# Weight slots of the first group exchanged, and the second group's x rows loaded before the output projection

**Profiler page.** One profiled execution on the slowest core, in us unless ns is written; L12 is line 12 of the kernel. 1 busy time (PEld: TensorE's weight loads), 2 busy tenths in 40 slices (PEclk: granted clock), 3 DMA queues, 4 the chain that ended last, 5 costly groups with the idle time before them and its releaser, 6 DMA issues.

```text
span 3373.3 us, 31005 instructions
## 1 busy us (share of the span) xinstructions
PE 2823.6 (84%) x9134; PEld 1589.5 (47%) x9134; DVE 2492.0 (74%) x5834; ACT 711.8 (21%) x1826; POOL 2122.5 (63%) x2128
## 2 busy tenths in 40 slices
PE   8988998889898887969887789878887777777765
PEld 5866685645454443535544555533443333333320
DVE  1267977789898888778788777767877667777764
ACT  2232211221411112222222111111221211221211
POOL 0045655556776666666677666667667777767775
PEclk9999999999999998989986799989998889989888
DMA  8879999999999999999999999999999999999998
GB/s 303 293 293 357 354 405 403 406 382 406 369 399 410 411 406 405 403 402 396 407 393 409 409 410 410 410 404 396 408 401 398 410 409 409 407 394 408 396 407 317
DMA packets 374296, 1317.05 MB, mean 390 GB/s; under 512 B 37985, under 2 KB 42849, under 8 KB 374113
## 3 DMA queue, kind: packets, MB, share of 16 engines
q0 software_dynamic: 304608, 1108.41, 83.4%
q1 hardware_dynamic: 69520, 206.66, 15.9%
HBM read 1303.64 MB, written 12.26 MB: 390 GB/s over the span
## 4 chain that ended last, share of the span: by engine, by line
POOL 26%; PE 24%; DMA 23%; issue 13%; DVE 13%; ACT 2%; DVEq 0%; POOLq 0%; SPq 0%; ACTq 0%
DMA v_ring_sb<-peer_v,i_all_sb 17%; POOL v_ring_sb L1981 13%; POOL u_ring_sb L1969 13%; PE ps L1282 9%; DVE u_ring_sb L1870 5%; PE ps L1193 4%; DMA u_ring_sb<-peer_u,i_all_sb 3%; PE ps L1229 3%; PE ps L1198 2%; PE ps L958 2%; DVE h_buf_sb L1884 2%; PE ps L976 1%; PE ps L1208 1%; ACT area_sb L1365 1%; DMA v_ring_sb<-peer_v,i_packed_sb 1%
## 5 line engine op out<-in xcount | busy, mean ns | idle before, releaser
L1282 PE MATMUL ps<-v_ring_sb,diag_sb 128*128 128x512 f32 x2712 | 1396.6, 668 | 407.6 <-DMA v_ring_sb<-peer_v,i_all_sb 359.1
L1969 POOL DMA_INDIRECT u_ring_sb<-peer_u,i_all_sb x1024 | 1027.9, 1004 | 734.9 <-DVE u_ring_sb L1870 277.0
L1870 DVE SCALAR_TENSOR_TENSOR u_ring_sb<-u_ring_sb,ps 128x1024 f32<-128x1024 f32 x1056 | 1252.1, 1216 | 243.3 <-DMA u_ring_sb<-peer_u,i_all_sb 209.2
L1981 POOL DMA_INDIRECT v_ring_sb<-peer_v,i_all_sb x1024 | 1026.0, 1002 | 462.8 <-issue 275.3
L1282 PEld LDWEIGHTS ps<-v_ring_sb,diag_sb 128*128 128x128 f32 x2712 | 562.7, 214 | 1152.2 <-issue 639.1
L1884 DVE SCALAR_TENSOR_TENSOR h_buf_sb<-v_ring_sb,c_sb,h_buf_sb 128x1024 f32<-128x1024 f32 x346 | 444.8, 1286 | 269.9 <-DMA v_ring_sb<-peer_v,i_all_sb 247.6
L1501 ACT ACTIVATE diag_sb<-ident_sb,c_sb 128x128 f32<-128x128 f32 x678 | 226.1, 392 | 1396.8 <-DVE c_sb L1880 1372.7
L1193 PE MATMUL ps<-xnT_sb,w_ring_sb 128*128 128x256 f32 (+3 forms) x1280 | 330.1, 411 | 1.7 <-DVE feats_sb L1668 1.7
L1193 PEld LDWEIGHTS ps<-xnT_sb,w_ring_sb 128*128 128x128 f32 x1280 | 234.9, 192 | 100.1 <-issue 28.8
L1229 PE MATMUL ps<-xnT_sb,w_ring_sb 128*128 128x256 f32 (+3 forms) x896 | 221.9, 407 | 5.3 <-DMA w_ring_sb<-w_q 4.5
L1229 PEld LDWEIGHTS ps<-xnT_sb,w_ring_sb 128*128 128x128 f32 x896 | 162.7, 194 | 67.4 <-issue 11.3
(11 more groups left out here) (266 smaller groups left out, 2141.6 us busy)
## 6 DMA issues: line engine op xcount, KB each, us to landing
w_ring_sb<-w_d SPq DMA_DIRECT2D x40, 1536.0 KB, 10.5
w_ring_sb<-w_q SPq DMA_DIRECT2D x14, 2048.0 KB, 19.9
w_ring_sb<-w_b SPq DMA_DIRECT2D x10, 2048.0 KB, 14.9
u_ring_sb<-peer_u,i_all_sb POOLq DMA_INDIRECT x1024, 14.1
v_ring_sb<-peer_v,i_all_sb POOLq DMA_INDIRECT x1024, 14.2
w_ring_sb<-w_out SPq DMA_DIRECT2D x6, 2048.0 KB, 20.8
feats_sb<-x SPq DMA_DIRECT2D x12, 512.0 KB, 10.8
u_ring_sb<-w_d SPq DMA_DIRECT2D x4, 1536.0 KB, 6.5
```

Of the source, the lines that this page charges most:

```text
L1282: last = mm(ps[0:M, half, :], diag[:, n % 2, j, 0:M], v_ring[:, n % 2, j, half * 512:(half + 1) * 512], start=opens, stop=closes)
L1870: V.add(v.scalar_tensor_tensor(u, u, 1.0, n2_cur[:, :], ALU.mult, ALU.mult, accum_out=act4[:, n % 2, j:j + 1]), dots, NB * n + j + 1)
L1969: g.indirect_dma_start(u_ring[:, n % 2, j, :], None, t["peer_u"], index(n, j)).then_inc(u_in[n % 2][j], 16)
L1981: g.indirect_dma_start(v_ring[:, n % 2, j, :], None, t["peer_v"], index(n, j)).then_inc(v_in[n % 2][j], 16)
```

**Starting point.**

- time, median of 3 runs: 3371.41 us (3371.39 to 3371.47)
- profiled execution's span: 3373.3 us
- TensorE busy: 2823.6 us (84%)
- VectorE busy: 2492.0 us (74%)
- GpSimd busy: 2122.5 us (63%)
- DMA: 1317.05 MB, mean 390 GB/s
- gather queue, share of the 16 DMA engines' span: 83.4%
- other data queue (weights, x rows, stores): 15.9%

**Reference program.**

```python
h = x + jnp.sum(gate * proj, axis=2) @ p['w_out']      # three branches, merged by gates
return h + peer(rmsnorm(h, p['norm2_g']), p)
...
q = (xb @ wq).reshape(t, PEER_HEADS, 2, PEER_HALF)     # peer: 8 heads, 2 x 128 keys, top 16
...
a = jax.nn.gelu(jnp.einsum('td,thkd->thk', xb, pu[e]), approximate=False)
return jnp.einsum('thk,thkd->td', g.astype(xb.dtype) * a, pv[e])
```

**Change tried.** The first group's slots are dealt in another order. Its output weights go into slots 0 and 1 (they were in 2 and 3), its first two query weights into slots 2 and 3 (they were in 0 and 1). The first two u batches, which overwrite slots 2 and 3, now wait for those queries. The second group's x rows are loaded, squared and scaled behind the first group's last gate and ahead of `out` in every engine's list; before, these units stood among the last queries. That load now waits for the last gate's projection and no longer for the norm of the first group.

```diff
@@ front_units
     out += [("gate", g, i, j) for i in range(DC) for j in gate_order(i)][1 if g == 0 else 0:]
+    if g == 0:
+        ahead = GROUP_TILES[1]
+        out += [("load_x", t) for t in ahead] + [("square", feed(t)) for t in ahead] + [("scale", feed(t)) for t in ahead]
     out += [("load_hb", t) for t in tiles if not starts_group(t)]
@@ with_first_keys
-    if g + 1 < NG:
+    elif g + 1 < NG:
         tiles = GROUP_TILES[g + 1]
         keys += [[("load_x", x) for x in tiles], [], [("square", feed(x)) for x in tiles], [], [("scale", feed(x)) for x in tiles]]
@@
-FIRST_SLOTS = (4, 5, 2, 3, 0, 1)
+FIRST_SLOTS = (4, 5, 0, 1, 2, 3)
@@ load_x
-                if g:
+                if g == 1:
+                    sp.wait_ge(f_mm, upto("proj", 0, DC - 1, gate_order(DC - 1)[-1]))
+                elif g:
                     sp.wait_ge(n2_ready, GROUP_TILES[g - 1][-1] + 1)
@@ gather_u
-                if n >= 2:
+                if n < 2:
+                    pool.wait_ge(f_mm, upto("query", 0, 4 * n + 3))
+                else:
                     pool.wait_ge(dots, NB * (n - 2) + 2 * half + 2)
```

**Predicted.** The prediction took the stretch from the first group's last gate to its first gathers as bound by latency, not throughput. It summed 4 us lost and 4 to 5 us regained to about -1 us: 3370 us, range 3361 to 3378.

**Effect.** Run time stayed within half a per cent, up by 0.18%.

The changed kernel takes 3376.12 us (median of 21 runs, 3372.30 to 3379.74), the kernel before 3369.61 us beside it (21 runs, 3366.31 to 3374.37). The ratio is 1.0018, with a 95% interval of 1.0012 to 1.0024: about 6 us slower, where about 1 us faster was forecast.

What follows compares the result with a forecast made beforehand.

Steps and rivals of the forecast that it cites:

- the mechanism of the cost: Before the first gathers: VectorE must scale two x tiles before evicting the output projection; transposes, queries and gathers about 4 us later.
- the size of that delay: Serial stretch before the first gathers: second scaling ends near 181, evictions and norm near 184, so about 4 us later.
- The landing of the x rows: Behind the last query weights: DMA engines drain at about 173.7 us, 1 MB more lands near 176.5.
- the return of 4 to 5 us: Second group's transposes and first block: without two scalings there (3.3 us), that block starts within a microsecond of before.
- gathers on DMA queues free of weights: First group's gathers: start 4 us later, but weights asked for some 20 us earlier leave their queues free; no separate size.
- The case that the forecast named for the other side: x rows land near 181, queries start 9 us later, half comes back: 3376 us, over 3378 if nothing; no separate chance.

**Why the prediction was wrong.**

**The main cause.** The changed kernel is 0.18% slower (0.12 to 0.24%) because the scalings of the next group's x rows stand ahead of the residual adds in VectorE's in-order list, so that the serial stretch ahead of the first gathers waits for a load that it does not need. The transposes for the queries came 23.2 us after the start of the output projection instead of 16.2, and the first gather 48.5 us after it instead of 39.6. With the squares and scalings moved behind those transposes, and all else of the change kept, the ratio was 0.9996 (0.9987 to 1.0005), 3367.17 us against 3368.61 us, and the transposes were back at 16.2 us.

**Right: the mechanism of the cost.** The forecast said that VectorE must scale two x tiles before it may add the residual, and that this delays transposes, queries and first gathers. In the trace after, the projection's second half was done at 175.83 us and the adds began at 182.37. The Trainium skill says in "TensorE: Matmul & The Clock Gate", section "Architectural detail: the array is 16× 32×32, not 1× 128×128", that the queues of ScalarE and VectorE are strictly first in, first out; this trace agrees, since VectorE idled 17.31 us ahead of the first scaling, the last 10 of them with the projection's first half done (before the change its add ran 7.2 us after the projection's start).

**Wrong: the size of that delay, forecast as 4 us.** It was 7.0 us at the transposes and 8.9 us at the first gather. Three terms were mis-sized or left out: 1.9 and 1.3 us ahead of the transposes, and 1.9 us behind them.

- The landing of the x rows. The forecast put it 12.5 us after the projection's start: it read a DMA share of 0.74 in the 5 us up to 175 as engines that drain at 173.7 us, and added 1 MB. But a mean share does not say when a load is complete. Before the change the share fell slowly, with 96 GB/s still moved from 174 to 176 us, and the last query weights landed at 176.6 us, 12.6 us after the projection's start: already later than the 12.5 that the forecast gave the rows behind them. In the changed kernel these weights landed 13.1 us after the projection's start and the two tiles of x 14.4 and 15.7 us after it; the first square started with the first of them. With the x loads asked for ahead of the last 2 MB of query weights it started at 8.5 us, and the transposes came 5.9 us sooner: the landing passes one for one into the delay, and 1.9 us of the miss are here (14.4 against 12.5).
- ScalarE's table. After the first square it loads a table for the root (177.44 to 178.72 us), on the path, since the unit that had loaded it ahead of need (at 162.69 us before the change, with TensorE busy) now stands behind the squares. That is 1.3 us that the forecast left out.
- TensorE's clock. It idled 9.21 us for the norm, and its granted clock was 0.50 from 180 to 190 us (1.2 GHz of 2.4) and 0.71 from 190 to 195. Before the change, with 2.19 us idle, it was 0.66 from 180 to 185 and full after that. From the transposes to the first gather the changed kernel takes 25.3 us and the one before 23.4: 1.9 us more, for the same matmuls.

**Wrong: the return of 4 to 5 us.** The second group's transposes no longer waited (their wait was 4.84 us), but its first block waited 5.78 us for VectorE instead of 2.46, because the first batch's dot products, late by the same delay, and a part of the choice of experts behind them stood ahead of its evictions. From the first gather to that block the gap to the kernel before shrank from 8.9 to 5.3 us: 3.5 us returned, which is the two scalings taken out of this place (3.48 us before, 218.51 to 221.99). The forecast had sized these scalings nearly right, at 3.3 us; the rest of its 4 to 5 us had no price of its own but the hope of freer DMA queues, and did not come. So the sum was 8.9 lost and 3.5 regained, 5.3 us after rounding, where the forecast had 4 against 4 to 5; the timed ratio corresponds to 6.1 us (0.0018 of 3369.6).

**Wrong: that gathers on DMA queues free of weights help.** With the slots exchanged alone, the next group's two weight blocks were asked for at 169 and 176 us instead of 191 and 199, and the kernel took 1.0004 of the time before (0.9994 to 1.0013), so that a gain of 2 us is not excluded. The DMA engines moved 2.4 MB more from 150 to 200 us and 2.4 MB less from 200 to 250, and the first gather came at the same time after the projection's start (39.6 us). Idle DMA time ahead of the gathers ends when the choice of experts is done, and filling it gives nothing that this resolution shows.

**Left out: the plan.** The program deals the second group's units to the first group's expert batches by their estimated costs. Taking the scalings out of the first of these batches made it deal 12 later ones anew. With the old lists put back, the changed kernel still took 1.0020 (1.0011 to 1.0029), so this carries no part of the loss that shows.

The case that the forecast named for the other side (x rows at 181 us, queries 9 us later, half of it given back, 3376 us) has the time that was measured, but only in part its reasons. On the time axis of the kernel before, the second tile of x landed near 179.6 us, not 181, and the queries' transposes came 7.0 us later, not 9; the table load and the clock, which it did not name, made up the rest, and 3.5 of 8.9 us came back. Whether the better order is a gain over the kernel before stays open: 0.9996 includes 1.

**What to carry to other kernels.**

Work that is fetched early may be put early on the queue that loads it, but its compute belongs behind the serial chain in the lists of in-order engines, unless its data is sure to be there first. When a load joins a queue, take its landing from the landing of what is asked for ahead of it, not from a mean busy share, and look at whether a small urgent load can go ahead of a large one. And before an idle resource is filled, ask what ends its idle time: here it was the choice of experts, not the bytes.

**What the hardware showed that was not expected.**

The same idle time of TensorE did not bring the same clock. Before the change, and with the scalings behind the transposes, it waited 2.2 us for the norm. In windows of 2 us the granted clock before was 0.65 from 181 to 183 us, 0.50 from 183 to 185 and 0.99 behind that; with the scalings behind the transposes it was 0.88 from 177 to 179, 0.50 from 179 to 185 (1.2 GHz of 2.4) and 0.91 from 185 to 187. There the first gather came 1.3 us later after the same transposes (40.9 against 39.6 us), while ScalarE waited for the first queries, not they for it. This is one trace of each kernel, and whether the kernel or the single execution makes the difference stays open.

ScalarE's table load costs 1.28 us, and the next instruction starts 0.02 us after it (177.44, then 178.74 us). The Trainium skill gives about 1283 ns for the load in "ScalarE: Activation LUTs", section "What ACT_TABLE_LOAD costs", and this trace agrees; the page adds a drain of about 1380 ns to each switch of sets, and the trace shows none here, ahead of the load (the instruction before it ended at 177.43 us) or behind it.
